# First projection block split into three passes, zero products ahead of the first transposes

### What is the reference?

```python
def first_block(x, norm_mix, w_in, ...):
    h = rmsnorm(x, norm_mix[l])
    proj = h @ w_in[l]              # 256 x 1024 by 1024 x 2832
    a_q, a_f, a_i, a_g, b_x, b_g, c_q, c_k, c_v, c_g, c_lr = jnp.split(proj, IN_SPLITS, axis=-1)
    o_a = hgrn2_mixer(a_q, a_f, ...)
    o_b = rglru_mixer(b_x, b_g, ...)
    o_c = gla_mixer(c_q, c_k, c_v, c_g, c_lr, ...)
    x = x + jnp.concatenate([o_a, o_b, o_c], axis=-1) @ w_out[l]
    ...
return second_block(x, ...)
```

### What does the change do?

The first block waits for the high weights alone, runs its 8 high by high products as pairs of xTh arrive, then 8 high weights by xTl, then waits for the low weights and runs 8 low by high. It accumulates in bank 1 instead of bank 4. Five products of zeros, 512 columns each, are put into bank 2 ahead of the transposes.

```diff
             def t_block(c, z, b, first=False):
-                wait_low(pe, c)
-                for k in range(KD):
-                    if first and k % 2 == 0:
-                        pe.wait_ge(h_low.sem, h_low[0, k // 2])
-                    i = mm3(bank[b][:, 0:S], (hi_gu...[:, k, z * P:(z + 1) * P], lo_gu...),
-                            (xTh[:, k, :], xTl[:, k, :]), k == 0, k == KD - 1)
+                hv, lv = (t_[c % 2][:, :].rearrange("p (k n) -> p k n", k=KD)[:, :, z * P:(z + 1) * P] for t_ in (hi_gu, lo_gu))
+                if first:
+                    pe.wait_ge(wt_high.sem, wt_high[c])
+                    for k in range(KD):
+                        if k % 2 == 0:
+                            pe.wait_ge(h_high.sem, h_high[0, k // 2])
+                        pe.matmul(bank[b][:, 0:S], hv[:, k, :], xTh[:, k, :], start=k == 0, stop=False)
+                    for k in range(KD):
+                        if k % 2 == 0:
+                            pe.wait_ge(h_low.sem, h_low[0, k // 2])
+                        pe.matmul(bank[b][:, 0:S], hv[:, k, :], xTl[:, k, :], start=False, stop=False)
+                    wait_low(pe, c)
+                    for k in range(KD):
+                        i = pe.matmul(bank[b][:, 0:S], lv[:, k, :], xTh[:, k, :], start=False, stop=k == KD - 1)
+                else:
+                    wait_low(pe, c)
+                    for k in range(KD):
+                        i = mm3(bank[b][:, 0:S], (hv[:, k, :], lv[:, k, :]), (xTh[:, k, :], xTl[:, k, :]), k == 0, k == KD - 1)
                 i.then_inc(t_done.sem, t_done.one((c, z)))
...
             pe.transpose(bank[0][:, 0:8], rows[0:8, :], ident[0:8, 0:8]).then_inc(...)
+            pe.wait_ge(cleared_p.sem, cleared_p["zeros"])
+            fill(2, 5)
             first_norm()
...
-            t_block(0, 0, 4, first=True)
+            t_block(0, 0, 1, first=True)
             t_block(0, 1, 5)
...
             dve.wait_ge(t_done.sem, t_done[0, 0])
-            dve.tensor_copy(gq[:, 0, :], bank[4][:, 0:S]).then_inc(...)
+            dve.tensor_copy(gq[:, 0, :], bank[1][:, 0:S]).then_inc(...)
```

More of the change, by code:

```diff
@@ L818, in t_block @@
             def t_block(c, z, b, first=False):
-                wait_low(pe, c)
-                for k in range(KD):
-                    if first and k % 2 == 0:
-                        pe.wait_ge(h_low.sem, h_low[0, k // 2])
-                    i = mm3(bank[b][:, 0:S], (hi_gu[c % 2][:, :].rearrange("p (k n) -> p k n", k=KD)[:, k, z * P:(z + 1) * P],
-                                              lo_gu[c % 2][:, :].rearrange("p (k n) -> p k n", k=KD)[:, k, z * P:(z + 1) * P]),
-                            (xTh[:, k, :], xTl[:, k, :]), k == 0, k == KD - 1)
+                hv, lv = (t_[c % 2][:, :].rearrange("p (k n) -> p k n", k=KD)[:, :, z * P:(z + 1) * P] for t_ in (hi_gu, lo_gu))
[16 more added lines that the diff above has]
+                        i = mm3(bank[b][:, 0:S], (hv[:, k, :], lv[:, k, :]), (xTh[:, k, :], xTl[:, k, :]), k == 0, k == KD - 1)
                 i.then_inc(t_done.sem, t_done.one((c, z)))
@@ L1886, in vector_program @@
             dve.wait_ge(t_done.sem, t_done[0, 0])
-            dve.tensor_copy(gq[:, 0, :], bank[4][:, 0:S]).then_inc(t_copied_v.sem, t_copied_v.one("q0"))
+            dve.tensor_copy(gq[:, 0, :], bank[1][:, 0:S]).then_inc(t_copied_v.sem, t_copied_v.one("q0"))
             weights_low(2)
```

### What does the profiler show before the change?

The page is one execution under the profiler, slowest core; times in us unless marked ns, Lnnn a source line. Parts: engine busy times, 40 slices in busy tenths (PEclk is TensorE's granted clock), DMA queues, the critical chain, the costliest instruction groups (busy, mean ns, idle before and its releaser), DMA issues.

```text
span 1415.4 us, 20673 instructions
## 1 busy us (share of the span) xinstructions
PE 1350.2 (95%) x8319; PEld 1182.6 (84%) x8319; DVE 917.4 (65%) x1342; ACT 724.6 (51%) x1142; POOL 92.8 (7%) x137
## 2 busy tenths in 40 slices
PE   6888999998999999999999999999999999999997
PEld 6787888887788888988888888888888988888886
DVE  4787776676665567646665666666658555766556
ACT  5556455555455553555355544455553555455552
POOL 2233000000000000610000000000000510000000
PEclk9997999999999999999999999999999999999999
DMA  7333376665476654431576556465663432376661
GB/s 229 95 109 115 114 210 204 203 202 176 124 233 193 194 179 126 120 119 55 149 232 196 179 179 208 158 199 179 189 188 111 147 120 76 104 238 189 198 201 38
DMA packets 301192, 229.19 MB, mean 162 GB/s; under 512 B 13083, under 2 KB 283818, under 8 KB 301098
## 3 DMA queue, kind: packets, MB, share of 16 engines
q1 hardware_dynamic: 301082, 227.88, 53.4%
q10 hardware_dynamic: 16, 0.00, 0.0%
HBM read 226.80 MB, written 1.05 MB: 161 GB/s over the span
## 4 chain that ended last, share of the span: by engine, by line
PE 70%; DVE 16%; ACT 9%; issue 2%; DMA 2%; POOL 1%; SPq 0%; DVEq 0%; ACTq 0%
PE bank L854 20%; PE bank L857 11%; PE bank L783 10%; PE bank L784 10%; PE bank L785 10%; DVE lo_gu L1684 5%; ACT hi_gu L1335 4%; PE bank L1235 2%; DVE lo_dn L1689 2%; PE bank L1204 2%; DMA st_dn<-in_ffn_w_down 2%; DVE conv L1849 1%; PE bank L1215 1%; DVE stats L1711 1%; DVE n L1734 1%
## 5 line engine op out<-in xcount | busy, mean ns | idle before, releaser
L854 PE MATMUL bank<-xT,hi_gu 128*128 128x512 f32 x1616 | 405.0, 393 | 3.7 <-DVE lo_gu L1684 3.7
L1684 DVE TENSOR_TENSOR lo_gu<-st_gu,hi_gu 128x2048 fp32r<-128x2048 f32 (+2 forms) x146 | 323.4, 2217 | 109.9 <-ACT hi_gu L1335 109.7
L854 PEld LDWEIGHTS bank<-xT,hi_gu 128*128 128x128 f32 x1616 | 297.2, 189 | 63.0 <-DVE lo_gu L1684 5.7
L1335 ACT ACTIVATE hi_gu<-st_gu 128x2048 fp32r<-128x2048 f32 (+3 forms) x147 | 270.1, 1842 | 0.7 <-DMA st_gu<-in_w_in 0.7
L857 PEld LDWEIGHTS bank<-xT,lo_gu 128*128 128x128 f32 x1616 | 220.7, 191 | 15.9
L857 PE MATMUL bank<-xT,lo_gu 128*128 128x256 f32 x1616 | 225.4, 283 | 0.0
L783 PE MATMUL bank<-hi_dn,actTh 128*128 128x512 f32 x436 | 172.6, 396 | 8.1 <-DVE actTl L1831 4.4
L784 PE MATMUL bank<-lo_dn,actTh 128*128 128x512 f32 x436 | 170.9, 392 | 0.0
L785 PE MATMUL bank<-hi_dn,actTl 128*128 128x512 f32 x436 | 169.9, 390 | 0.0
L1852 DVE TENSOR_TENSOR act<-act,bank 128x256 f32<-128x256 f32 x101 | 42.6, 421 | 172.9 <-ACT act L1432 172.9
L1342 ACT ACTIVATE hi_dn<-st_dn 128x1024 fp32r<-128x1024 f32 x109 | 114.6, 1056 | 70.8 <-DMA st_dn<-in_ffn_w_down 70.8
(11 more groups left out here) (273 smaller groups left out, 1885.7 us busy)
## 6 DMA issues: line engine op xcount, KB each, us to landing
st_gu<-in_ffn_w_gu SPq DMA_DIRECT2D x176, 512.0 KB, 5.1
st_dn<-in_ffn_w_down SPq DMA_DIRECT2D x109, 512.0 KB, 6.5
st_gu<-in_w_in SPq DMA_DIRECT2D x23, 1024.0 KB, 5.3
st_gu<-in_w_out SPq DMA_DIRECT2D x12, 1024.0 KB, 5.1
st_gu<-in_ffn_w_gate SPq DMA_DIRECT2D x21, 512.0 KB, 4.3
st_gu<-in_ffn_w_val SPq DMA_DIRECT2D x21, 512.0 KB, 5.6
st_gu<-in_w_in SPq DMA_DIRECT2D x10, 512.0 KB, 4.0
gb<-in_ln_g SPq DMA_DIRECT2D x6, 512.0 KB, 7.4
```

The lines of the kernel that those rows point to most:

```text
L854: pe.matmul(b[:, :], hv[:, w, k, :], xT[:, k, :, :].rearrange("p a b -> p (a b)"), start=k == 0, stop=k == KD - 1, skip_group_check=True)
L1335: i = act.activation(high, staged, ACT.Copy)
L1684: i = dve.tensor_tensor(low, staged, high.bitcast(F32), ALU.subtract)
```

### What were the times without the change?

| | |
|---|---|
| time, median of 3 (us) | 1418.49 |
| the profiled execution's own time (us) | 1417.01 |
| its span (us) | 1415.4 |
| TensorE (PE) busy | 1350.2 us, 95% |
| VectorE (DVE) busy | 917.4 us, 65% |
| ScalarE (ACT) busy | 724.6 us, 51% |
| GpSimd (POOL) busy | 92.8 us, 7% |
| mean granted clock of TensorE | 0.986 |
| HBM read | 226.8 MB |

### Did it help?

Change in run time: -0.27%.

The changed kernel takes 1415.92 us, the median of 9 runs (1413.45 to 1417.33), beside 1419.13 us for the kernel before in 9 runs of the same session; the ratio is 0.9973 with a 95% interval of 0.9965 to 0.9981, so 2.7 to 5.0 us less. A second comparison, in a later session, gave 1415.50 beside 1418.32, ratio 0.9983 (0.9974 to 0.9991). The two together say about 3 us, 0.2%.

What follows compares the result with a forecast made beforehand. The prediction took TensorE, waiting for GpSimd's low half of the first weights, to set the opening's pace. It summed 1418.5 - 3.3 + 0.2 = 1415.4 us, range 1414.0 to 1417.0.

Steps and rivals of the forecast that it cites:

- The opening is bound by TensorE waiting for GpSimd's low weights: Opening: TensorE sets the pace, its first product starting at 16.45 us after 3.19 us idle behind GpSimd's low half.
- Both operand sets are through at about 16.4, so only eight products remain, and 2.6 to 3.6 us come off: First block: 16 of 24 products run before the wait ends; the block takes 1.0 to 2.0 us, not 4.6; 3.3 taken.
- The zero products delay nothing and help the clock to be up: Ahead of the transposes: zero products fall into idle time and should help the clock; no separate size given.
- Chunk 2, the third of the weights, moves by about 2.2 us and costs 0.2: Third weight chunk: high half moves about 2.2 us earlier, not 3.3; low half ends near 26.2, losing 0.2 us.
- Behind that everything shifts whole: After chunk 2: the chain of waits from block to copy to split to scan shifts whole, with no further loss.
- the route the forecast named for a slower outcome: Later stages: more half clock, some 10 us of it cancelling the gain, ending at 1420; slower by over 0.2%: 0.03.

### Why was the prediction right, and where its path differed?

The main cause of the gain: 16 of the first block's 24 products run while GpSimd still makes the low half of the first weights, so only eight stand behind it; and by keeping TensorE at work there they also bring it to those eight at full speed. This can be read where the second block starts. In the kernel before, its first product is this one:

```profile
20.85 0.28 PE L783 MATMUL bank<-xT,hi_gu 128*128 128x256 f32 x1
```

That is 4.46 us after GpSimd's end at 16.39. In the changed kernel it is 1.12 us (17.34 less 16.22): 3.34 us less. With the old order and zero products filling TensorE's gap it was 3.04 us, so 1.42 us of the 3.34 are the clock and the other 1.92 the 16 products, at 0.12 us each. Taken the other way round, with the new order and no zero products, in an execution where the clock stayed at half, it was 2.21 us: 2.25 us come from the order alone and 1.10 from the clock. At the scan behind the first blocks the changed kernel kept 2.71 us of the 3.34 (25.78 us after GpSimd's end against 28.49). The rest went to the load of the third chunk: with that load put forward it kept 3.32.

Over whole runs it gained about 3 us: 1415.92 against 1419.13, and 1415.50 against 1418.32 in a second comparison. The forecast was 1415.4, 3.1 us less than the 1418.5 it started from. That the new order causes this is shown by whole runs too: without the zero products it took 1415.74 against 1418.24 and 1415.97 against 1418.32. How the lead of the opening reaches the end isn't shown: in the pair of profiles only 1.1 us of it is left there. So the close match of the totals is in part luck.

- *The opening is bound by TensorE waiting for GpSimd's low weights.* Right. The wait before was 3.19 us, and the products that still need the low weights start at 16.28 in the changed kernel, as GpSimd ends at 16.22.
- *Both operand sets are through at about 16.4, so only eight products remain, and 2.6 to 3.6 us come off.* Right: the eight products of high weights by the low part of x began at 14.89 and were through at 16.12. The forecast put the remaining eight at 0.7 us, from eleven matmuls a microsecond, and rounded up to 1.0. That count holds matmuls that only reach into the window; they step at 0.12 us, so eight take 0.96. The forecast took 3.3 us, and 3.34 is measured, counted from GpSimd's end.
- *The zero products delay nothing and help the clock to be up.* The first half is right: the five end at 8.53 us and the transposes start at 9.02. The second half is borne out by the traces, but not in the time. Behind the transposes a product of 43 columns takes 0.26 us in the changed kernel and 0.33 in the kernel before, so full speed is there by 12.5 us, ahead of the first real product. With the third chunk's load put forward it came at about 13.8 us. In the two profiles of the new order without zero products it came at about 15 and at 18.7 us. Alone, with the old order, they changed nothing (1418.48 against 1418.24 us, half clock from 16.7 us on as before). With the new order and without them the kernel took 1415.97 us, against 1415.50 with them in the same session, less than these runs resolve. By these few traces they insure against a late clock.
- *Chunk 2, the third of the weights, moves by about 2.2 us and costs 0.2.* The mechanism is right and the size is short. Its high half moved from 24.21 to 22.17, 2.04 us, held by the load (0.83 us of idle time put down to the DMA); its low half ended at 26.41 instead of near 26.2, and TensorE stood idle for 0.42 us. The 3.51 us by which the copy behind the fourth block moved (29.69 to 26.18) shrank to 2.87 at the next one (32.57 to 29.70): 0.64 us lost, not 0.2. The load put ahead of gate weights and masks gave 0.61 back.
- *Behind that everything shifts whole.* Up to the scan, yes: 44.88 to 42.00, 2.88 us. Further on, no: in the profiled pair 1.15 us is left at 350 us, and 1.1 at the end.

Where that pair lost its lead can be read from ScalarE. This is the kernel before, in the mixers' stage:

```profile
118.74 1.90 ACT L1335 ACTIVATE hi_gu<-st_gu 128x2048 fp32r<-128x2048 f32 x1
120.54 0.63 ACT L1507 ACTIVATE proj<-bank 128x256 f32<-128x256 f32 x2
121.19 1.28 ACT L1557 ACT_TABLE_LOAD   x1
```

and this the changed kernel, with the windows of TensorE just before:

```profile
116.58 1.90 ACT L1349 ACTIVATE hi_gu<-st_gu 128x2048 fp32r<-128x2048 f32 x1
118.39 0.36 ACT L1521 ACTIVATE proj<-bank 128x256 f32<-128x256 f32 x1
119.74 0.39 ACT L1521 ACTIVATE proj<-bank 128x256 f32<-128x256 f32 x1 [1.00 <-PE bank L785]
120.15 1.28 ACT L1571 ACT_TABLE_LOAD   x1
```

```profile
110.00:112.00 2.00, 1.95 (x24) 0.84 0.00 0
112.00:114.00 2.00, 2.00 (x15) 0.50 0.33 61
114.00:116.00 2.00, 2.00 (x16) 0.81 0.99 305
```

The lead is 2.16 us at the first row and 1.04 at the table load: after the stretch at half clock the second token product comes late and ScalarE waits 1.00 us for it, where it did not wait before. Another 0.76 us had gone earlier: two of GpSimd's level products stood at 87.68 and 97.98 us before, 10.30 apart, and stand at 84.78 and 95.84 now, 11.06 apart, behind a half-clock stretch from about 77 to 84 us where the kernel before has one from about 81 to 84. The second profile of the changed kernel has the long stretch and 11.05 us between them, the new order without the zeros has none there and 10.31.

At the second token product that second profile is worse off than the first:

```profile
121.52 0.38 ACT L1521 ACTIVATE proj<-bank 128x256 f32<-128x256 f32 x1 [2.48 <-PE bank L785]
121.92 1.28 ACT L1571 ACT_TABLE_LOAD   x1
```

It waits 2.48 us and loads the table at 121.92, 0.73 us behind the kernel before, so the whole lead is gone there. The other four profiles with a gain in the opening show the same wait, 2.46 to 2.49 us. Part of the lead returns behind it, and from 350 us on it hardly changes in five of these six: their spans are 1413.2 to 1415.9 us long, against 1415.4 for the kernel before and for the zeros alone. The profiled executions of these last two, 1417.01 and 1417.05 us, were themselves faster than their kernels' medians by 1.2 us or more, so a comparison with them shows less than the medians do.

This is the route the forecast named for a slower outcome, later stages at half clock; it took part of the gain and not all. Whether shifting the work makes such stretches likelier, or whether each execution draws its own, isn't settled: all six profiles in which the opening had a gain show a stretch at about 110 us that neither the kernel before nor the zeros alone show, which points at the shift, but that is one execution or two of each kernel.

### What carries over to other kernels?

When a product is a sum of parts whose operands come ready at different times, accumulate in the order of readiness, in a bank that no earlier reader still holds (here bank 1; no run tried the new order in bank 4). The wait for the last operand then has only its own part behind it. Filling a gap with real work pays twice where the gap also costs the clock: here 1.9 us of work and 1.4 us of speed by the start of the second block, while zero products that left the gap open paid nothing. Then look at the next load in line, since it was scheduled for the old pace. And don't count a lead at the opening as a lead at the end: in the pair of profiles the later stages took over half of it.

### What did the runs show of the hardware?

The granted clock reads 1.00 in the opening while TensorE runs at half speed. The first row here is the kernel before in its opening; the other two, from the same execution, have equal transposes and the same zero products later on:

```profile
9.12 3.65 PE L815 MATMUL bank<-ident,n 128*128 128x128 f32 x16 [2.78 <-DVE n L1805]
...
166.03 1.03 PE L793 MATMUL bank<-ident,n 128*128 128x128 f32 x8
166.90 0.81 PE L799 MATMUL bank<-zeros 128*128 128x512 bf16 x3
```

The transposes start 0.21 us apart in the opening and 0.11 at 166 us, half of that. Zero products start 0.22 us apart there and 0.43 in the changed kernel's opening (five in 2.31 us). So TensorE starts at half speed and rises after it has worked: at 19.6 us in the kernel before, by 12.5 in the changed one, at about 15 or 18.7 with the new order and no zero products. The column first reads 0.50 at 16.4 us in the kernel before, and never does in the opening of the kernels that kept TensorE fed. In an opening the spacing of equal instructions is the measure, not the column. The Trainium skill, TensorE: Matmul & The Clock Gate, section What's actually happening, says that "the default state is throttled, and activity releases the throttle"; the spacing in this trace agrees. The Trainium skill, same page, section Seeing it yourself, warns that the recorded clock events have been seen to be unreliable, which the window at 1.00 with products 0.21 us apart bears out. By the Trainium skill, same page, section What's actually happening, the number of slow matmuls at a start varies between runs of one kernel; the two profiles of the new order without zero products, up at about 15 and at 18.7 us, agree with that.
